# mLSTM passes: scores once per head, decay rows fetched from DRAM, diagonals masked by GpSimd before the exponentials

## What was changed

- The scores of a head are made once, as four matmuls of 512 columns into banks 2 to 5, and serve both directions; they were made for each pass, over its triangle alone.
- The rows of passes 0 and 1 are broadcast by TensorE, now into banks 6 and 7, both before the first pass. The rows of passes 2 to 7 are written to DRAM once and fetched from there, spread over the partitions, into `p1` itself.
- For these six passes GpSimd puts -1e30 on the dropped halves of the diagonal blocks, before ScalarE's exponentials, which run in place. VectorE's two masks and its minimum go there; passes 0 and 1 keep them.
- The values of pass 0 wait for both of the first sets of exponentials, where they waited for the turned columns.

```diff
     for n in range(N_SLABS):                                     # SyncE
+                if n == 6:
+                    sp.wait_ge(sem("log_rows"), 1)
+                    for back in range(2):
+                        for j, lo, hi, used in paired(back):
+                            sp.dma_start(decay_rows[H1 * back:H1 * back + H1, used:used + hi - lo],
+                                         neg_max[32 * back:32 * back + H1, lo:hi]).then_inc(sem("rows_out"), 16)
+                if n == 7:
+                    sp.wait_ge(sem("rows_out"), 2 * 16 * TOK)
+                for row in {7: (2,), 8: (3, 4), 9: (5,), 10: (6,), 11: (7,)}.get(n, ()):
+                    decay_row(row)
...
+            def decay_row(n):
+                head, back = n // 2, n % 2
+                sp.wait_ge(sem("pv1_done"), n - 1)
+                row = H1 * back + head
+                sp.dma_start(p1[:, back, :], decay_rows[row:row + 1, :].to_broadcast([P, 1280]))\
+                  .then_inc(sem(f"decay_in{back}"), 16)
...
             def exponentials1(n):
-                act.wait_ge(sem("bc1_done"), n + 1)
-                if n >= 2:
-                    act.wait_ge(sem("pv1_done"), n - 1)
+                if n < 2:
+                    act.wait_ge(sem("bc1_done"), n + 1)
+                else:
+                    act.wait_ge(sem("decay_masked"), n - 1)
                 for j, lo, hi, used in paired(back):
-                    ins = fn(p1[:, back, used:used + hi - lo], banks[5][:, lo:hi], ACT.Exp, bias=a_col[:, j, r:r + 1])
+                    part = p1[:, back, used:used + hi - lo]
+                    ins = fn(part, first_row_banks[back][:, lo:hi] if n < 2 else part, ACT.Exp, bias=a_col[:, j, r:r + 1])
...
             def weighted(n):
-                dve.wait_ge(sem("s1_done"), n + 1)
-                for bank, lo, hi in score_rows(back):
-                    do(dve.scalar_tensor_tensor(place[:, lo:hi], place[:, lo:hi], 1.0, banks[bank][:, 0:hi - lo], ALU.min, ALU.mult))
+                dve.wait_ge(sem("s1_done"), head + 1)
+                for j, lo, hi, used in sorted(paired(back)):
+                    part = place[:, used:used + hi - lo]
+                    if n < 2:
+                        do(dve.scalar_tensor_tensor(part, part, 1.0, score_banks[j][:, lo:hi], ALU.min, ALU.mult))
+                    elif j < TOK - 1:
+                        do(dve.tensor_tensor(part, part, score_banks[j][:, lo:hi], ALU.mult))
+                    else:
+                        last = dve.tensor_tensor(part, part, score_banks[j][:, lo:hi], ALU.mult)
+                if n >= 2:
+                    do.tell(last, "p1_made", n + 1)
+                    return
...
+            def decay_masked(n):                                  # GpSimd
+                head, back = n // 2, n % 2
+                pool.wait_ge(sem(f"decay_in{back}"), 16 * head)
+                two, two_more = diagonals(p1[:, back, :], back)
+                steps, side = ([[0, 2], [-1, P]], 1) if back else ([[0, 2], [1, P]], -1)
+                do(pool.affine_select(two, two, steps, ALU.is_ge, never, base=0, channel_multiplier=side))
+                do.tell(pool.affine_select(two_more, two_more, steps, ALU.is_ge, never, base=0, channel_multiplier=side),
+                        "decay_masked", n - 1)
+            for n in range(2, 6):
+                decay_masked(n)
             pool.wait_ge(sem("pool_inputs_in"), 32)
             for g, size in enumerate(WINDOWS):
+                if g == 2:
+                    decay_masked(6)
...
+            decay_masked(7)
...
             def broadcast(n):                                     # TensorE
-                r = 32 * (n % 2) + n // 2
-                if n:
-                    pe.wait_ge(sem("e1_made"), n)
-                pe.matmul(banks[5][:], pick1[:, r:r + 1].to_broadcast([P, P]), row_parts[:], start=True, stop=True)\
+                r = 32 * n
+                pe.matmul(first_row_banks[n][:], pick1[:, r:r + 1].to_broadcast([P, P]), row_parts[:], start=True, stop=True)\
                   .then_inc(sem("bc1_done"), 1)
-            def pass_scores(n):
-                if n:
-                    pe.wait_ge(sem("p1_made"), n)
-                for j, lo, hi, used in paired(back):
-                    bank, first = [(b, used - b0) for b, b0, b1 in score_rows(back) if b0 <= used < b1][0]
-                    last = pe.matmul(banks[bank][:, first:first + hi - lo], qk[:, 4 + head, P * j:P * j + P], qk[:, head, lo:hi],
-                                     start=True, stop=True)
+            def head_scores(head):
+                if head:
+                    pe.wait_ge(sem("p1_made"), 2 * head)
+                for j in range(TOK):
+                    last = pe.matmul(score_banks[j][:], qk[:, 4 + head, P * j:P * j + P], qk[:, head, :], start=True, stop=True)
                 last.then_inc(sem("s1_done"), 1)
             def pass_values(n):
                 pe.wait_ge(sem("p1_made"), n + 1)
                 if n:
                     pe.wait_ge(sem("h1_made"), n)
                 else:
-                    pe.wait_ge(sem("cols_made"), 1)
+                    pe.wait_ge(sem("e1_made"), 2)
...
-            broadcast(0)
-            pass_scores(0)
+            head_scores(0)
+            pe.wait_ge(sem("cols_made"), 1)
+            for n in range(2):
+                broadcast(n)
             for n in range(2 * H1):
                 for name, t in BESIDE[n]:
...
-                if n + 1 < 2 * H1:
-                    broadcast(n + 1)
                 pass_values(n)
-                if n + 1 < 2 * H1:
+                if n % 2 and n + 1 < 2 * H1:
...
-                    pass_scores(n + 1)
+                    head_scores(n // 2 + 1)
```

More of the change, by code:

```diff
@@ L188, in build @@
     p2 = [at(f"p2_{n}", [1280], f32, off) for n, off in enumerate((A + 93 * K, A + 98 * K, 0, 5 * K, 10 * K, A + 88 * K))]
+    decay_rows = nc.dram_tensor("decay_rows", (2 * H1, 1280), f32, kind="Internal").ap()
     sum_rows = nc.dram_tensor("sum_rows", (SSD_H, 1280), f32, kind="Internal").ap()
@@ L283, in paired @@
         return out
-    def score_rows(back):
-        return ((4, 0, 256), (3, 256, 768), (2, 768, 1280)) if back else ((2, 0, 512), (3, 512, 1024), (4, 1024, 1280))
     def diagonals(a, back):
@@ L294, in diagonals @@
         return far, near
+    score_banks, first_row_banks = [banks[n] for n in (2, 3, 4, 5)], [banks[n] for n in (6, 7)]
     pool_banks, turn_banks = [banks[n] for n in (2, 3, 5, 6)], [banks[n] for n in (7, 2, 3, 5)]
@@ L396, in _ @@
                 if n == SLAB0["z"] + 1:
-                    sp.wait_ge(sem("rows_out"), 16 * TOK)
+                    sp.wait_ge(sem("rows_out"), 3 * 16 * TOK)
                     sp.wait_ge(sem("small_turned"), 2)
@@ L1721, in _ @@
             do(pool.memset(win[:], 0.0))
+            never = pool.to_reg(-1e30)
+            def decay_masked(n):
[8 more added lines that the diff above has]
+                decay_masked(n)
             pool.wait_ge(sem("pool_inputs_in"), 32)
             for g, size in enumerate(WINDOWS):
+                if g == 2:
+                    decay_masked(6)
                 pool.wait_ge(sem("bank_free"), FREED["u"] + g + 1)
@@ L1767, in _ @@
             do.tell(pool.memset(cpad[:], 0.0), "pads_zeroed", 2)
-            never = pool.to_reg(-1e30)
             def row_masked(hd):
@@ L2079, in broadcast @@
             def broadcast(n):
-                r = 32 * (n % 2) + n // 2
-                if n:
-                    pe.wait_ge(sem("e1_made"), n)
-                pe.matmul(banks[5][:], pick1[:, r:r + 1].to_broadcast([P, P]), row_parts[:], start=True, stop=True)\
+                r = 32 * n
+                pe.matmul(first_row_banks[n][:], pick1[:, r:r + 1].to_broadcast([P, P]), row_parts[:], start=True, stop=True)\
                   .then_inc(sem("bc1_done"), 1)
-            def pass_scores(n):
-                head, back = n // 2, n % 2
-                if n:
-                    pe.wait_ge(sem("p1_made"), n)
-                for j, lo, hi, used in paired(back):
-                    bank, first = [(b, used - b0) for b, b0, b1 in score_rows(back) if b0 <= used < b1][0]
-                    last = pe.matmul(banks[bank][:, first:first + hi - lo], qk[:, 4 + head, P * j:P * j + P], qk[:, head, lo:hi],
-                                     start=True, stop=True)
+            def head_scores(head):
[3 more added lines that the diff above has]
+                    last = pe.matmul(score_banks[j][:], qk[:, 4 + head, P * j:P * j + P], qk[:, head, :], start=True, stop=True)
                 last.then_inc(sem("s1_done"), 1)
```

## What the kernel has to compute

```python
d = b[..., :, None] - b[..., None, :] + li[..., None, :]
d = jnp.where(tril, d, -jnp.inf)
inter = b + m[..., None]
m_t = jnp.maximum(inter, jnp.max(d, axis=-1))
w = jnp.exp(d - m_t[..., None])
...
s = jnp.einsum('bhtd,bhsd->bhts', q_c, k_c) * w
num = (jnp.einsum('bhts,bhse->bhte', s, v_c)
       + a[..., None] * jnp.einsum('bhtd,bhde->bhte', q_c, C))
den = jnp.sum(s, axis=-1) + a * jnp.einsum('bhtd,bhd->bht', q_c, n)
h = num / jnp.maximum(jnp.abs(den), jnp.exp(-m_t))[..., None]
```

## Baseline

| | before |
|---|---|
| median of 3 runs | 1659.68 us (1659.09 to 1660.52) |
| the profiled execution | 1660.22 us, span 1658.0 us |
| TensorE (PE) busy | 1635.0 us, 99% of the span |
| VectorE (DVE) busy | 1081.9 us, 65% |
| ScalarE (ACT) busy | 736.2 us, 44% |
| GpSimd (POOL) busy | 225.6 us, 14% |
| granted TensorE clock | 1.0 |
| chain that ended last | PE 91%, DVE 4%, ACT 2%, issue 1%, DMA 1% |

### Profiler output for the unedited kernel

How to read it: one execution, slowest core, us unless ns; L and a number is a source line. 1 busy time by engine, 2 the same in 40 slices (tenths; PEclk the granted TensorE clock), 3 DMA queues, 4 the chain that set the end, 5 groups by cost and what they waited for, 6 DMA issues and landing times.

```text
span 1658.0 us, 20295 instructions
## 1 busy us (share of the span) xinstructions
PE 1635.0 (99%) x7871; PEld 1312.6 (79%) x7871; DVE 1081.9 (65%) x1362; ACT 736.2 (44%) x971; POOL 225.6 (14%) x243
## 2 busy tenths in 40 slices
PE   6999999999999999999999999999999999999999
PEld 3888778888898887887666788886688888888887
DVE  2888887544475577786766855548768876642464
ACT  3543333222375235646776433548822454531241
POOL 0005100050220000001666100004600000000000
PEclk9999999999999999999999999999999999999999
DMA  9544422222222242225664222220032222222222
GB/s 381 197 185 175 159 77 80 99 102 102 102 102 83 96 152 81 95 84 176 230 211 170 76 102 74 96 102 26 2 127 88 91 102 102 94 86 100 102 102 102
DMA packets 30223, 195.32 MB, mean 118 GB/s; under 512 B 3376, under 2 KB 3856, under 8 KB 9904
## 3 DMA queue, kind: packets, MB, share of 16 engines
q1 hardware_dynamic: 26240, 167.66, 28.4%
q10 hardware_dynamic: 3888, 26.38, 4.0%
HBM read 189.66 MB, written 4.36 MB: 117 GB/s over the span
## 4 chain that ended last, share of the span: by engine, by line
PE 91%; DVE 4%; ACT 2%; issue 1%; DMA 1%; POOL 0%; ACTq 0%; SPq 0%; DVEq 0%; POOLq 0%
PE bank1to L1822 14%; PE bank1to L1824 14%; PE bank1to L1823 14%; PE bank L1822 13%; PE bank L1824 12%; PE bank L1823 12%; PE bank L2278 2%; PE bank1to L2394 1%; PE bank L2420 1%; PE bank L2406 1%; DMA x<-x_in 1%; DVE w_lo L994 1%; PE bank L2112 1%; PE bank1to L2094 1%; PE bank L1930 1%
## 5 line engine op out<-in xcount | busy, mean ns | idle before, releaser
L458 ACT ACTIVATE w_hi<-raw 128x2048 fp32r<-128x2048 f32 (+1 forms) x133 | 247.3, 1860 | 311.1 <-DMA raw<-slabs 298.7
L994 DVE TENSOR_TENSOR w_lo<-raw,w_hi 128x2048 fp32r<-128x2048 f32 (+1 forms) x125 | 290.7, 2326 | 99.6 <-ACT w_hi L458 96.2
L1822 PE MATMUL bank<-h,w_hi 128*128 128x512 f32 (+1 forms) x736 | 291.1, 396 | 0.9 <-ACT qa L458 0.7
L1823 PE MATMUL bank<-h,w_hi 128*128 128x512 f32 (+1 forms) x736 | 285.9, 388 | 0.0
L1824 PE MATMUL bank<-h,w_lo 128*128 128x512 f32 (+1 forms) x736 | 285.7, 388 | 0.0
L1822 PEld LDWEIGHTS bank<-h,w_hi 128*128 128x128 f32 x736 | 138.2, 188 | 35.9 <-issue 8.0
L1824 PEld LDWEIGHTS bank<-h,w_lo 128*128 128x128 f32 x736 | 138.2, 188 | 28.8
L1823 PEld LDWEIGHTS bank<-h,w_hi 128*128 128x128 f32 x736 | 138.3, 188 | 28.4 <-issue 1.2
L1822 PE MATMUL bank1to<-h,w_hi 128*128 128x512 f32 (+1 forms) x416 | 159.9, 384 | 0.0
L1824 PE MATMUL bank1to<-h,w_lo 128*128 128x512 f32 (+1 forms) x416 | 159.3, 383 | 0.0
L1823 PE MATMUL bank1to<-h,w_hi 128*128 128x512 f32 (+1 forms) x416 | 159.3, 383 | 0.0
(11 more groups left out here) (513 smaller groups left out, 2753.7 us busy)
## 6 DMA issues: line engine op xcount, KB each, us to landing
raw<-slabs SPq DMA_DIRECT2D x127, 1024.0 KB, 4.9
ada_chunk<-ada ACTq DMA_DIRECT2D x24, 1024.0 KB, 6.9
p<-sum_rows SPq DMA_DIRECT2D x32, 640.0 KB, 5.3
x<-x_in SPq DMA_DIRECT2D x4, 1024.0 KB, 9.3
spill_x<-x SPq DMA_DIRECT2D x1, 2048.0 KB, 10.9
x<-spill_x SPq DMA_DIRECT2D x2, 1024.0 KB, 5.8
out<-x SPq DMA_DIRECT2D x8, 256.0 KB, 2.0
raw<-slabs SPq DMA_DIRECT2D x2, 768.0 KB, 4.1
```

Of the source, the lines that this page charges most:

```text
L458: return act.activation(out, in_, f, **kw)
L994: do.tell(dve.tensor_tensor(w_lo[:, n % SLOTS, part], raw[:, n % SLOTS, part], w_hi[:, n % SLOTS, part].bitcast(f32), ALU.subtract), "w_sp ...
L1822: pe.matmul(out, w[0], a[0], start=start, stop=False)
L1823: pe.matmul(out, w[0], a[1], start=False, stop=False)
```

## Timing with the edit

The edit hardly moved the run time (+0.20%).

| | before | after |
|---|---|---|
| median of 12 runs | 1659.75 us (1659.09 to 1660.56) | 1663.42 us (1662.08 to 1664.42) |
| ratio | | 1.0020, 95% interval 1.0011 to 1.0028 |
| the profiled execution | 1660.22 us, span 1658.0 us | 1662.08 us, span 1660.3 us |
| TensorE busy | 1635.0 us | 1631.5 us |
| granted TensorE clock, mean | 1.0 | 0.998 |

A forecast was written before the change was run, and what follows sets the result against it. TensorE was taken to bound the eight passes. A 5.7 us stall minus 4.8 us of removed work is 0.9 us slower; about half of 3.1 us was added for the clock: 1662.2 us, range 1659.2 to 1666.0.

The forecast's parts named there:

- TensorE bounds the passes: In the eight passes, TensorE's longest listed wait is 0.6 us, so only what it gains or loses moves the end.
- Scores once per head and six broadcasts fewer: TensorE work removed in the eight passes: 3.4 us of scores and 1.4 us of broadcasts, together 4.8 us saved.
- A stall of 5.7 us at the first pass: TensorE stands 5.7 us after the query tile until ScalarE has made both first exponentials; before, it stood not at all.
- The turned columns: Before the broadcasts, TensorE's wait for these columns is covered by the 3.44 us of scores.
- The rows through DRAM and GpSimd's masks: They have a pass and a projection tile or two of time, and stay hidden.
- VectorE's saved masks: In the passes they are worth little, as VectorE gates one pass only.
- The idle may lower the clock: After the first-pass stall TensorE's clock may fall; about half of 3.1 us, seen early in the kernel, was added.
- The way to the other side: At the first pass ScalarE's chain is exposed for only 2 us: 2.8 us lower, 1656.9 us.

## Looking back

### Why the prediction was right, and what it sized too small

The main cause of the outcome: the changed kernel is 3.7 us slower (1663.42 against 1659.75 us) because the values of the first pass must wait until ScalarE has made the exponentials of both first passes, for whose two broadcast rows the change took the banks that these values overwrite. TensorE stands 5.89 us and then works at half its clock for some 4 us. With ScalarE's second set of exponentials moved ahead of a copy, a weight copy and two DMA issues, and nothing else edited, the changed kernel takes 1654.75 us, 5.5 us less than the kernel before (1660.27 us in the runs taken beside it); with the wait alone put into the kernel before, that one takes 1668.47 us, 8.2 us more. The wait costs more than the rest of the change brings.

Point by point, the prediction of 1662.2 us (1659.2 to 1666.0; its terms add up to 1662.1):

- TensorE bounds the passes, so only its gains and losses count. Right: the stretch from TensorE's first score or broadcast to the last pass's values grew by 3.65 us, the parts ahead of it and behind it did not grow, and the medians differ by 3.67 us.
- Scores once per head and six broadcasts fewer save 4.8 us. Right: with the stall ordered away, the stretch is 3.87 us shorter than before (103.54 us from 86.57 to 190.11, against 107.41), although TensorE's wait for VectorE in pass 3 grew by 1.04 us (1.63 against 0.59), so 4.9 us less work. A head's scores take the forecast 3.44 us in the changed kernel's chain of waits:

```profile
138.85 1.72 PE bank1to L2131 x4
140.57 1.72 PE bank L2131 x4
```

- A stall of 5.7 us at the first pass, from the copy, the weight head, two DMA issues and four exponentials of ScalarE. Right: 5.89 us, with the same four parts.
- The turned columns, for which the two broadcasts now wait, are covered by the first scores. Right: TensorE shows no wait for them.
- The rows through DRAM and GpSimd's masks stay hidden. Right for TensorE, which shows no wait for either in the changed kernel, also once the stall is gone. They have less time to spare than forecast: without the stall ScalarE stood 1.2 us for GpSimd's masks at pass 4, but VectorE then waited 0.97 us for TensorE's scores, so TensorE did not feel it.
- VectorE's saved masks are worth little, as it gates one pass only. Right: it gates pass 3 alone, though TensorE's wait there grew by 0.29 us.
- The idle may lower the clock; about 1.5 us were added, half of the 3.1 us by which 16 records near the kernel's start were slower than the scores' rate. Here the size was off, and its basis was weak. Nothing was given for the half, and the profile before shows a granted clock of 1.00 beside those 16 records, which begin at 16.76 us (columns: length, busy time and instructions of the five engines, granted clock, DMA share, GB/s):

```profile
15.00:20.00 5.00, 3.24 (x4) 1.46 (x5) 0.00 (x0) 1.89 (x3) 0.00 (x0) 1.00 1.01 417
```

  So this row does not show the clock as their cause, which stays open; that the forecast of the clock came within 0.7 us is in part luck. At the first pass the granted clock was 0.50 from 100 to 105 us, the 20 value records took 4.62 us in place of 2.39, and from the first pass's values to the second's it took 15.36 us, against 13.18 in the kernel without the stall, where the clock stayed full: 2.2 us. That the clock did it is shown by TensorE being fed 24 matmuls that nothing reads during the same wait: the clock stayed at 1.00, the values took 2.47 us, and the kernel 1661.38 us, 2.0 less than the changed one. The page "TensorE: Matmul & The Clock Gate" of the Trainium skill, section "What's actually happening", says that the low clock is the default and activity is what releases it; this case agrees, 0.50 behind the idle and 1.00 with the filler.

The sum with the measured terms: 5.89 of stall, 2.2 of clock and 0.29 of VectorE, less the work removed, is 3.65 us; the removed work comes out of this as 4.7 us, where 4.8 were forecast. The forecast had 0.9 plus 1.5, or 2.4 us, and missed 1.3: 0.7 in the clock, 0.3 in pass 3, 0.2 in the stall, 0.1 in the work. Slower by over 0.2% had a chance of 0.38, and within 0.2% one of 0.56; the measured 0.22%, with an interval of 0.11% to 0.28%, lies on the line between the two. The way to the other side, a stall of 2 us only, did not occur by itself; the reordered ScalarE, which has no stall, shows what it would have been worth.

### What to carry to other kernels

When a change moves an intermediate into a bank or buffer that something later overwrites, list who must have read it, and look up in the other engine's order what stands ahead of that read: here a read that was due one pass later became due at once, behind a weight copy that has nothing to do with it. A stall of the engine that bounds the kernel is to be priced with its clock: the 5.9 us cost 8.1. And before a removal of work is judged by the total, the new wait should be taken away by order alone; here that turned a loss of 3.7 us into a gain of 5.5.

### What the hardware showed that was not expected

GpSimd's mask of 128x256 elements took between 0.41 and 2.34 us. Those of 0.78 us and more lie beside VectorE's instructions of 128x2048 elements with two inputs in SBUF, and end 0.3 us behind one. GpSimd's and VectorE's timelines in the changed kernel:

```profile
125.36 0.41 POOL L1757 TENSOR_SCALAR_AFFINE_SELECT p<-p 128x256 f32<-128x256 f32 x1 [15.61 <-DMA p<-decay_rows]
125.84 2.34 POOL L1758 TENSOR_SCALAR_AFFINE_SELECT p<-p 128x256 f32<-128x256 f32 x1
```

```profile
125.58 2.33 DVE L1014 TENSOR_TENSOR w_lo<-raw,w_hi 128x2048 fp32r<-128x2048 f32 x1
```

The "GPSIMD Engine Reference" of the Trainium skill, section "Specifications", says that GpSimd's SBUF interfaces are shared with VectorE and contended by VectorE's instructions with two SBUF inputs; these lines agree, 2.34 us against 0.41. It cost nothing here, since ScalarE came to those exponentials only at 129.09 us. In the kernel with the two sets of exponentials first, a mask of 1.43 us in place of 0.41 made up most of the 1.2 us for which ScalarE stood at pass 4, which TensorE did not feel.

The profiled run of the kernel with the two sets of exponentials first took 1656.96 us, its other five 1654.18 to 1655.01. In it the granted clock fell in a far stage, behind listed TensorE waits of 0.76 and 0.62 us only (columns as above):

```profile
1130.00:1135.00 5.00, 4.38 (x13) 2.33 (x13) 4.00 (x14) 3.07 (x11) 2.07 (x4) 0.73 0.00 2
```

The kernel before shows 1.00 throughout that stage. The fall accounts for under 1 us of the difference between the runs: from the first to the last of this stage's matmuls of q and k it is 67.9 us here (1125.06 to 1192.97), 67.4 in the kernel before and 67.1 in the changed one. Why a stretch that is mostly busy lost its clock in one run of six is left open.
